# A gated linear recurrence between matmuls: its input factor written as (1 + a) times a root, and its steps moved to other units

### What is the reference?

```python
def rg_lru(u, w_a, b_a, w_x, b_x, lam):
    r = jax.nn.sigmoid(block_diag_linear(u, w_a, b_a).astype(jnp.float32))
    i = jax.nn.sigmoid(block_diag_linear(u, w_x, b_x).astype(jnp.float32))
    log_a = -LRU_C * r * jax.nn.softplus(-lam.astype(jnp.float32))
    a = jnp.exp(log_a)
    b = jnp.sqrt(-jnp.expm1(2.0 * log_a)) * (i * u.astype(jnp.float32))
    ...
    _, h = lax.associative_scan(combine, (a, b), axis=1)   # h[t] = a[t] h[t-1] + b[t]
    return h.astype(u.dtype)

def second_block(...):
    u = causal_depthwise_conv_2(u, conv_w[l], conv_b[l])
    y_rnn = rg_lru(u, ...) * jax.nn.silu(g_rnn)
    ...
    y_attn = sliding_window_attention_with_sinks(q, k, v, sinks) * jax.nn.silu(g_attn)
    merged = (jax.nn.sigmoid(m_rnn) * (y_rnn @ w_rnn_out)
              + jax.nn.sigmoid(m_attn) * (y_attn @ w_attn_out))
```

### What does the change do?

`rec_a_square` and `rec_square` are gone. The tangent takes half of its argument, its root is taken directly, and the product with (1 + a) moves behind the root, into `rec_scan`. On ScalarE the exponents and tangents of a pair move from the group's first unit to its second, behind `window_pt` and `first_tap`; the roots move from the second unit to the fourth, ahead of the sigmoids (for the last pair to unit 18). The scans of a pair move from the fourth unit and the first of the next group to the first and second of the next group (for the last pair they stay in units 19 and 20). `first_tap` no longer waits for the product with (1 + a squared).

```diff
-            link(act.activation(lam, lam, ACT.Copy, scale=LRU_C))
+            link(act.activation(lam, lam, ACT.Copy, scale=LRU_C / 2))
...
                 if c >= 2:
                     act.wait_ge(iu_ready, c - 1)
-                    act.wait_ge(bsq_ready, c - 1)
...
-            def rec_a_square(c):
-                act.wait_ge(a_exp, c + 1)
-                act.wait_ge(iu_ready, c + 1)
-                act.activation(UC[c % 2][:], YR[:, c, :], ACT.Square).then_inc(a_sq, 1)
-
             def rec_root(c):
-                act.wait_ge(bsq_ready, c + 1)
+                act.wait_ge(tanh_ready, c + 1)
                 act.activation(RR[c % 4][:], RR[c % 4][:], ACT.Sqrt).then_inc(bsqrt, 1)
...
-                if q == 0 and 0 < m <= KD // 2:
+                if q == 1 and 0 < m <= KD // 2:
                     rec_exp(2 * m - 2)
                     rec_exp(2 * m - 1)
-                    rec_a_square(2 * m - 2)
-                    rec_a_square(2 * m - 1)
-                if q == 1 and 0 < m <= KD // 2:
+                if j in (7, 11, 15, 18):
                     rec_root(2 * m - 2)
                     rec_root(2 * m - 1)
...
-            def rec_square(c):
-
-                dve.wait_ge(a_sq, c + 1)
-                dve.wait_ge(tanh_ready, c + 1)
-                dve.scalar_tensor_tensor(RR[c % 4][:], UC[c % 2][:], 1.0, RR[c % 4][:], ALU.add,
-                                         ALU.mult).then_inc(bsq_ready, 1)
-
             def rec_scan(c):
+                dve.wait_ge(a_exp, c + 1)
                 dve.wait_ge(bsqrt, c + 1)
+                link(dve.scalar_tensor_tensor(RR[c % 4][:], YR[:, c, :], 1.0, RR[c % 4][:], ALU.add,
+                                              ALU.mult))
                 dve.wait_ge(iu_ready, c + 1)
                 link(dve.tensor_tensor(RR[c % 4][:], RR[c % 4][:], II[c % 4][:], ALU.mult))
...
-                if q == 1 and 0 < m <= KD // 2:
-                    rec_square(2 * m - 2)
-                    rec_square(2 * m - 1)
                 if q == 1 and j < 16:
                     rec_conv(2 * m)
                 if q == 2 and j < 16:
                     rec_conv(2 * m + 1)
-                if q == 3 and 0 < m <= KD // 2:
-                    rec_scan(2 * m - 2)
-                if q == 0 and 1 < m <= KD // 2 + 1:
-                    rec_scan(2 * m - 3)
+                if j in (8, 9, 12, 13, 16, 17, 19, 20):
+                    rec_scan((8, 9, 12, 13, 16, 17, 19, 20).index(j))
```

More of the change, by code:

```diff
@@ L291, in program @@
         uc_first, uc_ready, bd_done = sem("uc_first"), sem("uc_ready"), sem("bd_done")
-        gate_ri, tanh_ready, a_exp, a_sq = sem("gate_ri"), sem("tanh_ready"), sem("a_exp"), sem("a_sq")
-        bsq_ready, bsqrt, iu_ready, h_ready = (sem("bsq_ready"), sem("bsqrt"), sem("iu_ready"),
-                                               sem("h_ready"))
+        gate_ri, tanh_ready, a_exp = sem("gate_ri"), sem("tanh_ready"), sem("a_exp")
+        bsqrt, iu_ready, h_ready = sem("bsqrt"), sem("iu_ready"), sem("h_ready")
         yr_ready, yg_sig, yg_ready = sem("yr_ready"), sem("yg_sig"), sem("yg_ready")
```

### What does the profiler show before the change?

How to read it: one execution, slowest core, us unless ns; L and a number is a source line. 1 busy time by engine, 2 the same in 40 slices (tenths; PEclk the granted TensorE clock), 3 DMA queues, 4 the chain that set the end, 5 groups by cost and what they waited for, 6 DMA issues and landing times.

```text
span 1394.5 us, 15819 instructions
## 1 busy us (share of the span) xinstructions
PE 1347.8 (97%) x6078; PEld 1078.2 (77%) x6078; DVE 846.1 (61%) x1121; ACT 636.2 (46%) x891; POOL 73.9 (5%) x71
## 2 busy tenths in 40 slices
PE   5999999999999999999999998999999998999998
PEld 4887666688868888888888887887866776777886
DVE  6548356799966666666667333545267776644444
ACT  4333667433234443333434222512368888745232
POOL 4000000000000020000000000300002220000000
PEclk8999999999999999999999999999999999999999
DMA  6522000133222222322223222332231121223321
GB/s 197 180 91 91 31 31 31 61 106 136 91 91 91 91 91 92 112 98 90 90 92 116 94 90 90 115 128 91 65 117 61 61 76 61 91 80 132 107 75 60
DMA packets 98283, 128.74 MB, mean 92 GB/s; under 512 B 2952, under 2 KB 80688, under 8 KB 97712
## 3 DMA queue, kind: packets, MB, share of 16 engines
q1 hardware_dynamic: 97648, 127.71, 27.4%
q10 hardware_dynamic: 576, 0.22, 0.1%
HBM read 121.63 MB, written 6.29 MB: 92 GB/s over the span
## 4 chain that ended last, share of the span: by engine, by line
PE 78%; ACT 8%; DVE 8%; issue 3%; DMA 1%; ACTq 1%; SPq 0%; DVEq 0%
PE PS L1548 77%; ACT WH L549 2%; PE PS L1615 1%; DVE WL L946 1%; DVE SMALL L1396 1%; ACT S2A L774 1%; DMA STAGE<-in_w_in 1%; DVE CACC L1068 1%; DVE S2A L1391 1%; DMA ROWS<-in_lru_lambda 0%; ACT S2B L774 0%; DVE S2B L1391 0%; ACT PT L785 0%; DVE SPB L1133 0%; ACTq L507 0%
## 5 line engine op out<-in xcount | busy, mean ns | idle before, releaser
L549 ACT ACTIVATE WH<-STAGE 128x1024 fp32r<-128x1024 f32 x214 | 225.6, 1056 | 495.8 <-PE PS L1548 483.7
L946 DVE TENSOR_TENSOR WL<-STAGE,WH 128x1024 fp32r<-128x1024 f32 x214 | 275.2, 1288 | 233.1 <-ACT WH L549 232.8
L1548 PE MATMUL PS<-XH,WH 128*128 128x512 f32 x960 | 382.7, 399 | 1.1 <-DVE ATT L1101 0.8
L1548 PE MATMUL PS<-XH,WL 128*128 128x512 f32 x960 | 374.3, 390 | 0.0
L1548 PE MATMUL PS<-XL,WH 128*128 128x512 f32 x960 | 374.2, 390 | 0.0
L1548 PEld LDWEIGHTS PS<-XH,WH 128*128 128x128 f32 x960 | 180.5, 188 | 45.1 <-issue 5.0
L1548 PEld LDWEIGHTS PS<-XL,WH 128*128 128x128 f32 x960 | 180.6, 188 | 38.9 <-issue 2.7
L1548 PEld LDWEIGHTS PS<-XH,WL 128*128 128x128 f32 x960 | 180.4, 188 | 38.1
L1548 PE MATMUL PS<-WH,XH 128*128 128x512 f32 x224 | 88.3, 394 | 5.4 <-DVE WL L946 5.4
L1548 PE MATMUL PS<-WH,XL 128*128 128x512 f32 x224 | 87.9, 392 | 0.0
L1548 PE MATMUL PS<-WL,XH 128*128 128x512 f32 x224 | 87.9, 392 | 0.0
(11 more groups left out here) (287 smaller groups left out, 1931.2 us busy)
## 6 DMA issues: line engine op xcount, KB each, us to landing
STAGE<-in_w_in SPq DMA_DIRECT2D x52, 1024.0 KB, 5.0
STAGE<-in_w_up SPq DMA_DIRECT2D x22, 1024.0 KB, 5.1
STAGE<-in_w_down SPq DMA_DIRECT2D x11, 1024.0 KB, 4.9
STAGE<-in_w_out SPq DMA_DIRECT2D x4, 1024.0 KB, 4.9
STAGE<-in_w_rnn_out SPq DMA_DIRECT2D x4, 1024.0 KB, 5.0
STAGE<-in_w_attn_out SPq DMA_DIRECT2D x4, 1024.0 KB, 5.0
STAGE<-in_w_o SPq DMA_DIRECT2D x4, 1024.0 KB, 5.0
XTOK<-in_x SPq DMA_DIRECT2D x4, 512.0 KB, 5.5
```

The source lines that it names most:

```text
L549: act.activation(ring(WH, n), staged(n), ACT.Copy).then_inc(hi_done, 1)
L946: dve.tensor_tensor(ring(WL, n), staged(n), ring(WH, n).bitcast(F32), ALU.subtract)\
L1548: return pe.matmul(out_, lhsT, rhs, start=start, stop=stop, skip_group_check=True)
```

### What were the times without the change?

| | |
|---|---|
| time, median of 3 runs | 1396.41 us (1395.83 to 1397.12) |
| the profiled execution | 1396.26 us, span 1394.5 us |
| TensorE busy | 1347.8 us (97%) |
| VectorE busy | 846.1 us (61%) |
| ScalarE busy | 636.2 us (46%) |
| GpSimd busy | 73.9 us (5%) |
| the chain of waits, by engine | PE 78%, ACT 8%, DVE 8% |
| TensorE's waits for the copy of L785, 950 to 1200 us | 10.1 us in 7 waits |
| exponents of the recurrence, first and last start | 1050.4 and 1150.0 us |

### What did the forecast say?

The prediction took TensorE as nearly the bound in the recurrence's sixteen units; 1396.4 less 5.9 us of waits gave 1390.5, the tail giving or taking one. It forecast 1390.6 us, between 1388.0 and 1394.6.

### What happened to the run time?

New time over old: 1.0022, so close to no change.

The kernel after the change takes 1398.8 us (median of 20 runs, 1394.28 to 1401.68) against 1395.95 us (1393.83 to 1397.12) of the kernel before: the ratio is 1.0022, with a 95% interval of 1.0015 to 1.0029. It is slower by about 3 us. Executions of one kernel lie several us apart, and their mean granted clock differs with them (the kernel after took 1394.28 us at 0.991 and 1401.68 us at 0.986), so that a profiled execution need not lie at the median. That of the kernel after took 1397.84 us with a span of 1396.1 us. VectorE is busy for 853.0 us (846.1 before), ScalarE for 628.3 us (636.2 before), GpSimd for 77.0 us (73.9 before), with the same operations on GpSimd.

A forecast was written before the change was run, and what follows sets the result against it.

The forecast's parts named there:

- the four waits for the copy go: TensorE's waits at the product of probabilities with V, once per four-unit group: 5.9 us should go, copy up to 3.6 us earlier.
- three table loads fewer: On ScalarE, one table load fewer in most groups, because the exponents share a table with the next softmax; no time given.
- what comes back is smaller: Costs against the 5.9 us: first tap about 1 us, with slack; roots ahead of sigmoids and unit 18's copy, 0 to 2 us.
- VectorE does the same number of passes: In the recurrence, VectorE's number of passes was to stay the same; no time was given for it.
- a first tap of the convolution waits for GpSimd: A first tap may wait about 1 us for GpSimd, which gates after a later scan; this was said to have slack.
- The way to slower that was named: Roots and load, 2.44 us in each of four groups, delay sigmoids for block-diagonal matmuls: 9.8 us, 1400.3 us; slower had chance 0.08.

### Why was the prediction wrong?

**The main cause.** The kernel is slower because the moves made ScalarE late for work that TensorE needs, at three places. In units 11 and 15 the roots and their table load (2.46 us) now stand ahead of the gate sigmoids, and ScalarE can't begin this run of work earlier, since it waits for VectorE's maximum of the window; TensorE, which had not waited for these sigmoids before, waits 2.32 and 1.93 us for them. In unit 18 the last roots stand ahead of a copy, and TensorE's wait for it grew from 1.55 to 3.88 us. With all roots put back right behind their exponents, and nothing else undone, the kernel took 1388.5 us, 0.9958 of the time before (0.9943 to 0.9973), while the change takes 1.0022 of it; the wait for that copy fell to 1.39 us and the two for the sigmoids to 0.51 us together.

**Right: the four waits for the copy go.** The prediction said that TensorE's waits of 2.22, 0.91, 1.83 and 0.91 us for the copy of the turned probabilities, 5.9 us together, would go when squares and exponents no longer stand ahead of that copy. In the trace after the change none of them is there. Most of this is the new formula's doing, which drops the squares. With the new formula alone and every step in its old unit the first fell to 1.18 us and the others went, and the kernel took 1393.07 us, 0.9983 of the time before. The stage also needs three table loads fewer, as was said (21 in place of 24 between 1000 and 1240 us).

**Wrong: what comes back is smaller.** This is the step that failed. The prediction put the return from the moved roots at 0 to 2 us, and its sum carried none of it. It measured 4.25 us for the sigmoids and 2.33 us for the copy behind the last roots, 6.6 us in all, more than the 5.9 us won. From unit 4 to unit 22 the stage took 151.10 us in place of 148.35, and these 2.75 us are near the difference of the medians, 2.85 us. The waits alone do not add up to it: one at unit 22 (1.76 us before) had gone as well, so that by them the stage would be about 1 us shorter. The remaining 3.8 us or so are, for the most part, TensorE's matmuls at half clock, for 3.4 us behind the first wait for the sigmoids and for 6.8 us at the copy; at full clock waits take their place, as the end of this section tells. With the last two roots alone put back a unit the kernel took 1395.79 us (1.0001): that place is worth about 3 us, and the other roots, ahead of the sigmoids, the rest.

**Right in number, wrong in place: VectorE does the same number of passes.** Product, product and scan (2.6 us) moved to just ahead of the mask and maximum of units 10 and 14, on which the softmax on ScalarE waits. With those two scans put behind the maximum the waits for the sigmoids were gone and the kernel took 1391.94 us (0.9974), with the roots where the change has them. A delay on VectorE and one on ScalarE add up along one path, and taking away either is nearly enough. Of the 7.14 us for which ScalarE waits for that maximum most is ScalarE's own work that moved away, and not lateness: counted from unit 10's values on TensorE, the softmax starts at 10.7 us in the kernel after, at 10.1 us in the kernel before, and at 7.6 us with the two scans put back. The sum for unit 12 is then, as an estimate, 0.6 us from VectorE and 2.5 us from the roots, less the 0.75 us by which the sigmoids had been early: about 2.3 us, and TensorE waited 2.32 us.

**Missed: GpSimd slows VectorE.** The prediction asked only whether a first tap of the convolution waits for GpSimd, about 1 us; that was right, as it waited 0.2 us. What was missed is that VectorE runs slower beside it. The first scan of a pair now ends later, GpSimd's four operations then run without a pause beside VectorE's unit 9, and the convolution there takes 4.32 us in place of 2.33. With GpSimd's gate product cut to a few columns, the convolution took 2.30 us, the softmax started at 7.8 us in place of 10.7, and the kernel took 1393.26 us, 0.9972 of the time before.

The SBUF page of the Trainium skill (SBUF — State Buffer, section "SBUF: two separate sides") says that VectorE and GpSimd share a pair of ports that one of them holds for a whole instruction while the other is blocked; on VectorE's side it names instructions with two inputs in SBUF, against one of GpSimd that reads SBUF. The trace agrees, for operations of this kind: the first of the convolution's three passes took 2.75 us and the others 0.75, a sum of four elements took 1.25 us beside GpSimd's product and 0.16 us before, and two of GpSimd's products took 3.54 us in place of twice 1.27.

**The way to slower that was named** was this one, roots ahead of the sigmoids, at 9.8 us over four groups. It was of the right kind, and its 1400.3 us lie near the measured 1398.8 us, in part by luck, since it counted the roots' full length in every group. It measured 4.25 us in two groups: behind the first pair's roots TensorE did not wait, and the fourth pair's have no sigmoids of the recurrence behind them, but the copy. It took VectorE's load ahead of the maximum for the roots to show at the sigmoids, and that the prediction did not follow.

**Not the cause: the clock.** The granted clock fell to 0.50 behind the waits of 2.32 and 3.88 us in the kernel after. With fourteen unused matmuls put into the wait of 3.88 us it stayed at 1.00 over the whole stage in the trace, and the stage still took 150.55 us, 2.2 us more than before: TensorE waited 2.97 us at unit 16 and 2.28 us at unit 22 instead. The stage was paced by ScalarE and VectorE, so TensorE's slow stretches used time in which it would have stood. The median of that kernel, 1398.18 us (1.0022), is no better than that of the change; the traced execution itself took 1395.03 us, mostly because a half-clock stretch ahead of the stage was missing in it, and the stage of its other executions was not traced.

### What carries over to other kernels?

When steps move between units of a list that an engine works in order, follow each consumer on the bounding engine and ask what now stands ahead of it on every engine of its path; a wait removed from one place is won only if the moved work lands in idle time, as the roots did behind the exponents. Where GpSimd and VectorE both work on two inputs in SBUF at the same time, count GpSimd's operations as work of VectorE, as the convolution here showed (4.32 us in place of 2.33), and look at when they start, not only at how long they take. An engine's longer idle time is no measure of how late its releaser is: count from a common event, as from unit 10's values here.

### What did the runs show of the hardware?

What half clock costs depends on what comes next. From late in the wait of 3.88 us until about 1176 us the granted clock was 0.50, and the window's scores took 2.09 us in place of 1.14; yet with full clock in its place the stage was only 0.55 us shorter (150.55 us), because the next wait was set by ScalarE. A stretch of the same length near 860 us did cost time: from the same matmul there (at 860.69 us in the kernel after) to unit 4's values it took 173.2 us in the one execution without the stretch, and 175.4 to 176.3 us in the seven with it. The clock rows at the wait of 3.88 us in the kernel after (windows view, columns as above):

```profile
1167.00:1171.00 4.00, 0.12 (x3) 0.03 (x2) 2.94 (x5) 3.98 (x7) 0.00 (x0) 0.83 0.00 0
1171.00:1172.00 1.00, 1.00 (x4) 0.26 (x4) 0.97 (x4) 1.00 (x1) 0.00 (x0) 0.50 0.00 0
```

That is the lower of TensorE's two levels, 1.2 of 2.4 GHz. The Trainium skill's page TensorE: Matmul & The Clock Gate (Part 1) says that an idle TensorE falls to the lower level and that activity releases it; the rows agree, but the length of a wait alone does not tell whether the clock falls: the same wait of 2.32 us at unit 12 was followed by a product of 3.00 us in the kernel after and by one of 1.95 us, at full clock, in the kernel with the added matmuls, and there a wait of 2.97 us was followed by 1.95 us too.
